# Latent attention scores taken in pairs of key blocks, with 64-row rotary products

### Which function is being tuned?

```python
def mla_attention(c_q, c_kv, k_rope_raw, g_q, w_uq, g_kv, w_ukv, cos, sin):
    q = (rmsnorm(c_q, g_q) @ w_uq).reshape(B, S, B_HEADS, B_NOPE + B_ROPE)    # 4 heads, 128 + 64
    q_nope, q_rope = q[..., :B_NOPE], apply_rope(q[..., B_NOPE:], cos, sin)
    kv = (rmsnorm(c_kv, g_kv) @ w_ukv).reshape(B, S, B_HEADS, B_NOPE + B_VDIM)
    k_nope, v = kv[..., :B_NOPE], kv[..., B_NOPE:]
    k_rope = apply_rope(k_rope_raw, cos, sin)                    # (B, S, 64), shared by the heads
    s = (q_nope . k_nope + q_rope . k_rope) * (128 + 64) ** -0.5     # per head
    s = where(key_chunk <= query_chunk, s, -inf)                 # chunks of 64
    return softmax(s) @ v

for i in range(DEPTH):
    z = rmsnorm(h, norm_mix[i]) @ w_in[i]
    mixed = concat(A(z) * silu(gate_a), B(z) * silu(gate_b))
    h = h + mixed @ w_out[i]
    h = h + (p[i] @ w_pe[i]) * sigmoid(rmsnorm(h, norm_ple[i]) @ w_pg[i] + b_pg[i])
return rmsnorm(h, norm_final)
```

### What was edited?

B's units go in pairs. A pair's two latent products come first, then its two rotary products, of 64 rows each: block i reads rows 64i to 64i + 63 of the key and query tiles. All four are one entry of the schedule with one increment at its end, and the pair is issued once both banks are free. The zero padding is gone; instead a copy on VectorE puts each head's rotary query into the other half of the rows too. The key tile held its rotary rows twice before. One pair of B now follows four units of A.

```diff
--- before.py
+++ after.py
@@ -282,9 +282,12 @@
                             h.wait_ge(sems[k], v)
                         if fn is None:
                             continue
-                        ins = fn(h)
+                        fns = fn if isinstance(fn, tuple) else (fn,)
+                        ins = first = fns[0](h)
+                        for f in fns[1:]:
+                            ins = f(h)
                         if waits:
-                            ins.wait_op(sems[waits[0][0]], waits[0][1], "sem-ge")
+                            first.wait_op(sems[waits[0][0]], waits[0][1], "sem-ge")
                         if incd is not None:
                             ins.then_inc(sems[incd[0]], incd[1])
                 getattr(block, handles[e])(body)
@@ -354,6 +357,10 @@
         c = 0.002 + n / 2330 if n >= 256 else max(0.027, 0.012 + n * 0.00035)
         S.op("pe", lambda h: h.matmul(out, lhsT=lhsT, rhs=rhs, start=start, stop=stop, skip_group_check=skip),
              reads=reads, writes=writes, inc=last, cost=c)
+
+    def mm_all(items, reads, writes):
+        fns = tuple(lambda h, i=i: h.matmul(i[0], lhsT=i[1], rhs=i[2], start=i[3], stop=i[4]) for i in items)
+        S.op("pe", fns, reads=reads, writes=writes, cost=sum((0.002 + max(fsize(i[0]), 64) / 2330) * i[5] for i in items))
 
     def mm4(out, lhsT, rhs, reads, writes, last):
         S.op("pe", lambda h: h.matmul(out, lhsT=lhsT, rhs=rhs, start=True, stop=True), reads=reads, writes=writes,
@@ -921,8 +928,10 @@
                 for k2 in range(2):
                     h0 = k2 * 64
                     hh = 2 * pp + k2
-                    TT(QB[h0:h0 + 64, qbase + 2048 + hh * 512:qbase + 2048 + (hh + 1) * 512], scf(5)[h0:h0 + 64, :],
-                       scf(6)[h0:h0 + 64, :], ALU.add, [sc_r[5], sc_r[6]], [qb_r[b]])
+                    qr0 = qbase + 2048 + hh * 512
+                    TT(QB[h0:h0 + 64, qr0:qr0 + 512], scf(5)[h0:h0 + 64, :], scf(6)[h0:h0 + 64, :], ALU.add, [sc_r[5], sc_r[6]],
+                       [qb_r[b]])
+                    COPY(QB[64 - h0:128 - h0, qr0:qr0 + 512], QB[h0:h0 + 64, qr0:qr0 + 512], [qb_r[b]], [qb_r[b]], half=True)
             S.flag(f"S1r_{l}_{n}")
 
             if n >= 1:
@@ -1026,17 +1035,21 @@
                 dma(mix_d[n, :, c, :], MX[:, c, :], [mx_r[c]], [mix_dr[n][c]], f"d_mx{c}")
 
             def b_scores(hh, j):
-                r = max(0, j - 4 * t)
-                c0 = r * 128
-                bk = SB2.next()
                 slot = (n - t + j // 4) % 5
-                jj = j % 4
                 q = b * 4096
-                mm(PS[bk][:, c0:SL], CKT[:, slot, jj * 128:(jj + 1) * 128], QB[:, q + hh * 512 + c0:q + (hh + 1) * 512], True, False,
-                   [ckt_r[slot], qb_r[b]], [PR[bk]], False)
-                mm(PS[bk][:, c0:SL], CKT[:, slot, 512 + jj * 128:512 + (jj + 1) * 128],
-                   QB[:, q + 2048 + hh * 512 + c0:q + 2048 + (hh + 1) * 512], False, True, [krt_r[slot], qb_r[b]], [PR[bk]], True)
-                return bk
+                bks, lat, rope = [], [], []
+                for i in range(2):
+                    c0 = max(0, j + i - 4 * t) * 128
+                    k0 = (j + i) % 4 * 128
+                    bk = SB2.next()
+                    bks.append(bk)
+                    h0 = slice(i * 64, (i + 1) * 64)
+                    lat.append((PS[bk][:, c0:SL], CKT[:, slot, k0:k0 + 128], QB[:, q + hh * 512 + c0:q + (hh + 1) * 512], True,
+                                False, 1.0))
+                    rope.append((PS[bk][:, c0:SL], CKT[h0, slot, 512 + k0:640 + k0],
+                                 QB[h0, q + 2048 + hh * 512 + c0:q + 2048 + (hh + 1) * 512], False, True, 0.6))
+                mm_all(lat + rope, [ckt_r[slot], krt_r[slot], qb_r[b]], [PR[k] for k in bks])
+                return bks
 
             def b_exp(hh, j, bk, pi):
                 c0 = max(0, j - 4 * t) * 128
@@ -1086,20 +1099,26 @@
             for i, u in enumerate(ua):
                 units.append(u)
                 if i % MIX == MIX - 1 and k < len(ub):
-                    units.append(ub[k])
-                    k += 1
+                    units.extend(ub[k:k + 2])
+                    k += 2
             units.extend(ub[k:])
-
-            def scores(u):
-                return a_scores(u[1], u[2]) if u[0] == "a" else b_scores(u[1], u[2])
+            nu = len(units)
 
             banks = {}
+
+            def issue(k, freed):
+                if k >= nu or k in banks:
+                    return
+                kind, hh, j, _ = units[k]
+                if kind == "a":
+                    banks[k] = a_scores(hh, j)
+                elif freed >= k - 1:
+                    banks[k], banks[k + 1] = b_scores(hh, j)
+
             later = {}
             state = {}
-            nu = len(units)
-            for k in range(min(2, nu)):
-                banks[k] = scores(units[k])
-            a_done_at = None
+            issue(0, -1)
+            issue(1, -1)
             for k in range(nu + 16):
                 for fn in later.pop(k, []):
                     fn()
@@ -1108,8 +1127,8 @@
                 kind, hh, j, lastu = units[k]
                 pi = ptrot.next()
                 (a_exp if kind == "a" else b_exp)(hh, j, banks.pop(k), pi)
-                if k + 2 < nu:
-                    banks[k + 2] = scores(units[k + 2])
+                issue(k + 1, k)
+                issue(k + 2, k)
                 key = (kind, hh)
                 if key not in state:
                     if kind == "a":
@@ -1135,7 +1154,7 @@
             S.flag(f"T_{l}_{n}")
 
         rcprot = Rot(range(4))
-        MIX = 2
+        MIX = 4
         ACC_A = 6
 
 
@@ -1299,10 +1318,6 @@
                 S.join(hown_r[1], hx_r[1])
             MEMSET(qav[64:128, :, 0, :], 0.0, [], [qa_r])
             MEMSET(qav[0:64, :, 1, :], 0.0, [], [qa_r])
-            for i in range(2):
-                for hh in range(4):
-                    h0 = 64 if hh % 2 == 0 else 0
-                    MEMSET(QB[h0:h0 + 64, i * 4096 + 2048 + hh * 512:i * 4096 + 2048 + (hh + 1) * 512], 0.0, [], [qb_r[i]])
             for i in range(2):
                 MEMSET(VA[:, i, :, :], 1.0, [], [va_r[i]])
             if l == 0:
```

### What did one profiled run look like?

The page is one execution under the profiler, slowest core; times in us unless marked ns, Lnnn a source line. Parts: engine busy times, 40 slices in busy tenths (PEclk is TensorE's granted clock), DMA queues, the critical chain, the costliest instruction groups (busy, mean ns, idle before and its releaser), DMA issues.

```text
span 2180.7 us, 37170 instructions; the slowest of 8 cores (2165.2 to 2180.7 us)
## 1 busy us (share of the span) xinstructions
PE 2012.3 (92%) x14532; PEld 1018.2 (47%) x14532; DVE 1240.3 (57%) x2629; ACT 1258.2 (58%) x2333; POOL 177.7 (8%) x504
## 2 busy tenths in 40 slices
PE   4589999999998999999989899999988999999997
PEld 2234545454454555444434354545434455544443
DVE  5264745546473543765574664736466463367777
ACT  2254756665364767666633374748436486855654
POOL 4000100000010110000020000100000000000000
PEclk9799999999999999999999999999999999999998
DMA  8451312212123365665441210201012125444422
GB/s 174 127 157 50 108 60 77 73 49 81 42 75 62 75 126 163 199 179 158 123 153 41 69 59 25 78 20 64 23 66 59 40 72 150 141 134 138 145 92 83
DMA packets 108224, 207.85 MB, mean 95 GB/s; under 512 B 12188, under 2 KB 29328, under 8 KB 105488
## 3 DMA queue, kind: packets, MB, share of 16 engines
q1 hardware_dynamic: 99120, 177.68, 25.2%
q0 software_dynamic: 8928, 27.79, 7.6%
HBM read 181.18 MB, written 52.03 MB: 107 GB/s over the span
## 4 chain that ended last, share of the span: by engine, by line
PE 81%; DVE 8%; DMA 6%; ACT 2%; issue 1%; POOL 1%; SPq 0%; POOLq 0%; DVEq 0%; ACTq 0%
PE psa L355 78%; DMA sb_cs<-ropes 2%; ACT sb_pt L367 2%; PE psa L363 2%; PE psa L359 1%; DVE sb_hb L386 1%; DVE sb_sc L373 1%; POOL sb_rwc L373 1%; DMA sb_xs<-x 1%; DVE sb_mx L386 1%; DVE sb_pt L373 1%; DVE sb_pt L386 1%; DMA ropes<-sb_mx 1%; DVE sb_qb L373 1%; DMA sb_sc<-mixd 0%
## 5 line engine op out<-in xcount | busy, mean ns | idle before, releaser
L367 ACT ACTIVATE sb_pt<-psa 128x512 bf16<-128x512 f32 (+3 forms) x1248 | 643.9, 550 | 157.3 <-PE psa L355 138.4
L355 PE MATMUL psa<-sb_hb,sb_w 128*128 128x512 bf16 x2560 | 641.8, 385 | 25.8 <-DVE sb_sg L386 18.5
L355 PEld LDWEIGHTS psa<-sb_hb,sb_w 128*128 128x128 bf16 x2560 | 239.2, 98 | 282.6 <-issue 39.6
L355 PE MATMUL psa<-sb_qb,sb_ckt 128*128 128x512 bf16 (+3 forms) x1280 | 348.5, 351 | 2.1 <-ACT sb_pt L367 1.6
L355 PE MATMUL psa<-sb_qa,sb_ka 128*128 128x256 bf16 (+3 forms) x896 | 223.1, 305 | 14.6 <-ACT sb_pt L367 11.2
L355 PE MATMUL psa<-sb_ckvt,sb_pt 128*128 128x129 bf16 x2176 | 235.8, 222 | 0.7 <-POOL sb_pt L396 0.5
L373 DVE TENSOR_TENSOR sb_pt<-sb_pt,sb_eb 128x256 bf16<-128x256 bf16 (+2 forms) x608 | 170.1, 293 | 101.5 <-ACT sb_pt L367 97.2
L355 PE MATMUL psa<-sb_w,sb_hb 128*128 128x512 bf16 x768 | 194.0, 386 | 12.4 <-DVE sb_sc L373 11.5
L355 PEld LDWEIGHTS psa<-sb_ckvt,sb_pt 128*128 128x128 bf16 x2176 | 166.4, 98 | 81.5 <-POOL sb_pt L396 11.7
L355 PEld LDWEIGHTS psa<-sb_va,sb_pt 128*128 128x128 bf16 x2240 | 127.5, 99 | 97.7 <-DVE sb_pt L373 22.5
L355 PE MATMUL psa<-sb_va,sb_pt 128*128 128x65 bf16 x2240 | 155.9, 196 | 16.1 <-DVE sb_ona L373 7.4
(11 more groups left out here) (155 smaller groups left out, 2635.8 us busy)
## 6 DMA issues: line engine op xcount, KB each, us to landing
sb_xs<-x SPq DMA_DIRECT2D x112, 256.0 KB, 3.5
mixd<-sb_mx SPq DMA_DIRECT2D x128, 128.0 KB, 2.0
sb_xs<-h SPq DMA_DIRECT2D x56, 256.0 KB, 3.1
sb_w<-w_in POOLq DMA_DIRECT2D x24, 512.0 KB, 12.4
sb_rb<-rows SPq DMA_DIRECT2D x38, 256.0 KB, 3.9
sb_cs<-ropes SPq DMA_DIRECT2D x32, 256.0 KB
sb_w<-h SPq DMA_DIRECT2D x32, 256.0 KB, 5.3
y<-sb_w SPq DMA_DIRECT2D x32, 256.0 KB, 2.1
```

Source lines behind the costliest of these rows:

```text
L355: S.op("pe", lambda h: h.matmul(out, lhsT=lhsT, rhs=rhs, start=start, stop=stop, skip_group_check=skip), reads=reads, writes=writes, inc=l ...
L367: S.op("act", lambda h: h.activation(out=out, in_=in_, func=func, **kw), reads=reads, writes=writes, cost=c)
```

### How fast was the old version?

| | |
|---|---|
| median of 3 runs | 2185.64 us |
| profiled execution, its own time | 2182.27 us |
| its span (slowest core) | 2180.7 us |
| spans of the 8 cores | 2165.2 to 2180.7 us |
| granted clock of TensorE, mean by core | 0.974 to 0.979 |
| PE busy | 2012.3 us (92%) |
| ACT busy | 1258.2 us (58%) |
| DVE busy | 1240.3 us (57%) |
| POOL busy | 177.7 us (8%) |
| share of PE in the chain that ended last | 81% |

### What was expected?

TensorE was taken as the limit where the change acts, busy all of the last 50 us of layer 1's attention. From 2185.6 us, 38 gained, 26 lost to alternation and 4 of hidden waits gave 2170 us, range 2130 to 2215.

### What happened to the run time?

Change in run time: +3.1%.

The kernel after takes 2250.3 us (median of 4 runs) where the kernel before takes 2185.05 on the same chip. The ratio is 1.0308, with a 95% interval of 1.0294 to 1.0322, so it is 65 us slower. The profiled core spans 2247.2 us.

The account below looks back on a forecast made before the run.

Parts of the forecast that it names:

- The shorter rotary product of a pair is free: 54 us less: In B's score products, the array's halves run a pair's two rotary products side by side, saving 54 us over all pairs.
- -38 on the path: Of the 54 us saved, 12 in the last slices are counted already and 4 lost to imperfect filling: 38 gained.
- A pair takes 2.0 us when nothing fills its holes: Score products and exponentials of a pair alternate: about 0.85 us, then about 1.15 for two exponentials, 2.0 for 1.32 before.
- While projections are at hand the loss stays off the path, so only the last slice of each layer pays: 26 us: Next slice's projections fill the holes; each layer's last slice has 32 x 0.85 us, some 14 filled: 13 a layer, 26 in all.
- A longer interleave hides waits of the projections, 4 us: The longer interleave also hides some waits of the projections, a few us, entered in the sum as -4 us.
- The strongest way to the other side: The two halves don't overlap, so the 54 us never come and the alternation still costs 26 to 40: 2220 us.

### Why was the prediction wrong?

It said 2170 us, with a range up to 2215, and 9% for slower by over 2%. The kernel took 2250.3 us, 65 us more than before (2185.05).

**The main cause is the coupling of a pair.** The two units of latent attention wait together for both PSUM banks, and their two exponentials wait together for the last of four products. With full-row products in place of the halves, the coupled pairs take 2255.0 us, ratio 1.0316. With an own wait and an own increment for each unit they take 2181.0 us, ratio 0.9987. That is 72 us by the ratios. The order within a pair and the scheduler's modelled cost of a rotary product changed with it; raising that cost alone, in the kernel after, was worth some 6 us, 14 at most, and the order within a pair was not tried alone. The joint wait put back alone, with nothing else changed, costs 44 us, the joint increment alone 48. ScalarE's idle time ahead of the exponentials goes from 165.3 to 327.7 us with the coupling, and TensorE has not enough work at hand to fill all of these holes. The rest of the change adds up to about nothing: the new order of the units brought 14 us, the copies of the query took back some 15, and the 64-row products differ from full ones by less than the intervals.

**"The shorter rotary product of a pair is free: 54 us less" failed.** The two 64-row products do start 3 ns apart and share one slot. But the array changes from 128 rows to 64 and back: 312 ns from the full-row product to the 64-row one, and 319 back, for 216. These two changes cost 199 ns a pair, and the second slot saved is 216 (the engine's start to start time for 512 columns). A pair of full blocks takes 850 ns for 864, and the narrow pairs of the diagonal take longer than before (793 for 757, 473 for 340), since the price of a change does not shrink with the width. All pairs together come to 8 us more. Two runs show it: with all 128 rows put back in the same order the time is the same (1.0316 with an interval of 1.0297 to 1.0335, for 1.0308), and with only the rows cut to 64 in the kernel before it is 96 us slower. The term of -54 us, -38 on the path, should have been about 0: the prediction put the changes of rows at nothing.

The Trainium skill, "TensorEngine Tiling (Array Packing)", section Key Properties, says that "Mode switching requires drain", and that tiles of one mode can load weights and multiply in parallel. The trace agrees with both: the 64-row weights are loaded only at 864.49, 307 ns after the start of the full-row product ahead of them, when it has had its slot of 216 ns, and the two 64-row products start at 864.496 and 864.499 us. The Trainium skill, "TensorE: Matmul & The Clock Gate", Part 3, section The mechanism, says that a second tile of a group starts some 4 ns after the first; the trace has 3.

**"A pair takes 2.0 us when nothing fills its holes" held.** It took 2.11 us. The holes were seen ahead, and so was the reason for them. Two small misses partly offset each other: 0.97 us to the first exponential where 0.85 was put, and 1.08 for the two exponentials where 1.15 was put.

**"While projections are at hand the loss stays off the path, so only the last slice of each layer pays: 26 us" failed.** With full rows, from single units to coupled pairs, the stretches over 150 ns that TensorE loses between two starts grew by 32 us in the last slices, from 5.8 to 38.1, near the 26. But the coupling cost 72 us in all. Another 42 us of such stretches arose in and after the other slices, where projections of the next slice stood in the holes. They are put there in an order fixed ahead of time, and their own inputs have waits: much of the projection of a slice may start only when the banded attention of the slice before has ended. That this dependence is what leaves the holes open is argued from the program; no run took it away.

**"A longer interleave hides waits of the projections, 4 us" had the sign, and too small a size.** The new order of the units by itself brought 14 us (ratio 0.9936, 0.9910 to 0.9961); whether by hiding those waits, no run shows. Adding the 64 copies of the query, 288 ns each, brought it back to 1.0004, and the prediction gave them no term.

**The strongest way to the other side was "no overlap of the halves, and the alternation costs its 26 to 40: 2220 us".** It had the right sign for the wrong reason: the halves overlap, and the alternation costs 72 us for the 26 to 40 that it gave.

The lower clock is not shown to be a cause of its own. The kernel before has a granted clock of 0.974 to 0.979, the kernel after 0.962 to 0.968, and in stretches at the lower of the two levels (1.2 GHz) TensorE's starts come 30 us later in all, beyond what the widths of the products need at 2.4 GHz, than in the kernel before (slowest core). But the kernel with single units, their new order and the copies has 0.965 to 0.973 and takes 2184.7 us, as the kernel before does, and 22 of these 30 us are in it already. Coupling the pairs, with full rows, adds 6. How much of that is the lower level, and how much are waits that fall into such stretches, stays open.

### What carries over to other kernels?

Before two half-height products are put side by side, count the changes between full and half rows on either side of them. Here a change in and back cost 199 ns for 216 saved at 512 columns, and more than was saved at narrower ones. By that sum it should pay if several half-row slots stand behind one change, or if the products around them have half rows too; no run here tried either.

Whatever makes two units one entry of a schedule (one wait for two buffers, one increment for two results) undoes the double buffering between two engines; price it by itself, in every stage, since other work in the holes took up only part of it. With the wait joined alone the loss was 44 us, with the increment joined alone 48, for 72 with both.

### What did the runs show of the hardware that was not expected?

In these traces no weights were loaded under the running product where the rows changed from 128 to 64 or back: the 64-row weights come 307 ns after the start of a 512-column full-row product, while in the kernel before those of a full-row score product come 2 ns after the start of the product ahead (medians). The price is 96 ns on the way in and 103 on the way back at the 2.4 GHz level, and nearly the same for a single 64-row product (312 and 318 ns for 216) as for two side by side (312 and 319).

The losses did not add up: 44 us for the joint wait and 48 for the joint increment make 92, and both together took 72. The kernel with both has another order within a pair and another modelled cost of the rotary product, so not all of this difference need come from the waits.
